# Decoder trunk: branch squares summed on VectorE, and the last output turned to rows inside the last product tiles

### What does this kernel compute?

```python
def run_trunk(h, ...):
    for l in range(DEPTH):                     # DEPTH = 2
        xn = rms_norm(h, W['g_pre_mix'][l])
        ...                                    # mixer or attention, and memory attention
        mixed = jnp.concatenate([o_mix, o_mem], axis=-1) @ w_out
        h = h + rms_norm(mixed, W['g_post_mix'][l])
        f = rms_norm(h, W['g_pre_ffn'][l]) @ W['w_ffn_in'][l]
        f = (jax.nn.silu(f[..., :D_FF]) * f[..., D_FF:]) @ W['w_ffn_out'][l]
        h = h + rms_norm(f, W['g_post_ffn'][l])
    return h, ...
```

### What does the change do?

1. Norms 1, 3, 5 and 7: the squares of tiles 0 to 6 are added by VectorE into one tile `sq_sum`; TensorE averages two tiles (`sq_sum` and the square of tile 7) in place of eight.
2. In the last product (second half, layer 1) TensorE turns tile `c` of the stream to rows at block 4 of the eleven blocks of product tile `c`, and tile `c - 1` of the branch output, already times its gain, at block 9. ScalarE copies both out.
3. Norm 7 is taken per row: the squares serve as weights against a single column of 1/1024, so that each token's mean comes out on its own partition; VectorE then scales and adds rows of 1024 columns (`scaled_rows`). The transposes of `h` at the end and `add_normed` are gone, and the stores are issued from SyncE's queue.

```diff
+        sq_sum = state[:, :, :, :].rearrange("p a c v -> p (a c v)")[:, 0:T]
+        def sq_tile(c):
+            return gate[:, c % 2, :] if c else sq_sum
...
+        h_tok, y_tok = at(A_XL, 4, D), at(A_XH, 4, D)
+        h_new, y_new = at(A_XL + 4 * D, 512), at(A_XH + 4 * D, 512)
...
+            for m in range(TP // P):                       # SyncE
+                sp.wait_ge(out_ready, m + 1)
+                sp.dma_start(O[0][0, m * P:(m + 1) * P, :], y_tok[:, m, :]).then_inc(y_stored, 16)
...
-            for m in range(TP // P):                       # GpSimd
-                pool.wait_ge(sm_pt, NT1 + 2 * (m + 1))
-                store(O[0][0, m * P:(m + 1) * P, :], y_tok[:, m, :])
...
+            def mean_of_sums(n):                           # TensorE
+                for m, (x, ready, count) in enumerate(((sq_sum, sq_added, KD - 2), (sq_tile(KD - 1), sq_made, KD))):
+                    pe.wait_ge(ready, count * (n // 2 + 1))
+                    for a in range(2):
+                        last = mm(banks[:, 6 + a, 0:HALF], const("mean"), x[:, a * HALF:(a + 1) * HALF], start=(m == 0), stop=(m == 1))
+                last.then_inc(ms_ready, 1)
...
                     project_parts(w, (c % 2) * P, x_parts, nk, new_x if c == 0 else None)
-                    if c >= 2:
-                        mean_square(norm, sq_y, c - 2)
-                for c in range(KD - 2, KD):
-                    mean_square(norm, sq_y, c)
+                mean_of_sums(norm)
...
+            def turn_tile(x, c):
+                for m in range(4):
+                    nc.tensor.transpose(banks[:, 6, m * P:(m + 1) * P], x[:, c, m * P:(m + 1) * P], ident)
+                i = c // 4
+                return mm(banks[hp(i), 7, 0:P], x[:, c, TP:T], ident, start=True, stop=True)
+            def turn_stream(c):
+                if c == 1:
+                    pe.wait_ge(h_out, 1)
+                elif c:
+                    pe.wait_ge(y_out, c - 1)
+                turn_tile(h, c).then_inc(h_turned, 1)
+            def turn_output(c):
+                pe.wait_ge(y_gained, c + 1)
+                pe.wait_ge(h_out, min(c + 2, KD))
+                if c == KD - 1:
+                    pe.wait_ge(y_out, c)
+                turn_tile(y, c).then_inc(y_turned, 1)
+            def mean_per_row():
+                col = const("mean")[:, 0:1]
+                pe.wait_ge(sq_added, (KD - 2) * 4)
+                pe.wait_ge(sq_made, KD * 4)
+                for m in range(6):
+                    out = banks[:, m, 511:512] if m < 4 else banks[hp(m - 4), 4, 511:512]
+                    tok = slice(m * P, (m + 1) * P) if m < 4 else slice(TP, T)
+                    for q, x in enumerate((sq_sum, sq_tile(KD - 1))):
+                        last = mm(out, x[:, tok], col, start=(q == 0), stop=(q == 1))
+                last.then_inc(ms_ready, 1)
...
-                        project_parts(take_parts(), 0, f_parts, HF, new_f=None if c else KF * l + half * HF)
-                        if half and c >= 2:
-                            mean_square(norm + 2, sq_f, c - 2)
+                        if l and half:
+                            project_parts(take_parts(), 0, f_parts, HF, new_f=new_f, beside={4: (lambda: turn_stream(c)), 9: (
+                                lambda: turn_output(c - 1) if c else None)})
+                        else:
+                            project_parts(take_parts(), 0, f_parts, HF, new_f=new_f)
+                if l:
+                    mean_per_row()
+                    turn_output(KD - 1)
+                else:
+                    mean_of_sums(norm + 2)
...
+            def tile_out(dst, dst_new, c, ready, out):     # ScalarE
+                act.wait_ge(ready, c + 1)
+                f(dst[:, :, c * P:(c + 1) * P], banks[:, 6, :].rearrange("p (m t) -> p m t", m=4), ACT.Copy)
+                f(dst_new[hp(c // 4), (c % 4) * P:(c % 4 + 1) * P], banks[hp(c // 4), 7, 0:P], ACT.Copy).then_inc(out, 1)
...
                         if half:
+                            if l:
+                                tile_out(h_tok, h_new, c, h_turned, h_out)
+                                if c:
+                                    tile_out(y_tok, y_new, c - 1, y_turned, y_out)
...
-                            square(sq_f, y, c)
+                            square_tile(c, norm // 2 + 1, y[:, c, :])
+                            if l:
+                                f(y[:, c, :], y[:, c, :], ACT.Copy, scale=vec[:, c, G_POST_F + l:G_POST_F + l + 1]).then_inc(y_gained, 1)
...
+                act.wait_ge(ms_ready, 8)
+                link(f(small[:, 40:45], banks[:, 0:5, 511], ACT.Ln, bias=const("eps")))
+                f(small[:, 48:53], small[:, 40:45], ACT.Exp, scale=-0.5).then_inc(rstd_ready, 1)
+                tile_out(y_tok, y_new, KD - 1, y_turned, y_out)
...
+            def scaled_rows():                             # VectorE
+                dve.wait_ge(rstd_ready, 8)
+                dve.wait_ge(y_out, KD)
+                dve.wait_ge(h_out, KD)
+                for m in range(TP // P):
+                    v.scalar_tensor_tensor(y_tok[:, m, :], y_tok[:, m, :], small[:, 48 + m:49 + m], h_tok[:, m, :],
+                                           ALU.mult, ALU.add).then_inc(out_ready, 1)
+                v.scalar_tensor_tensor(y_new, y_new, small[:, 52:53], h_new, ALU.mult, ALU.add).then_inc(out_ready, 1)
+            def add_squares(c, i):
+                if 1 <= c < KD - 1:
+                    dve.wait_ge(sq_made, KD * i + c + 1)
...
+                    v.tensor_tensor(sq_sum, sq_sum, sq_tile(c), ALU.add).then_inc(sq_added, 1)
...
-            add_normed(7, G_POST_F + 1)
+            scaled_rows()
```

More of the change, by code:

```diff
@@ L84 @@
 A_MASKP, A_MASKC, A_MASKN, A_VCLASS, A_V0, A_VS = 10368, 5504, 13440, 14592, 16640, 17664
-A_YT = 0
 ARENA = A_RSTD + 2 * T
@@ L252, in trunk @@
         h = at(A_H, KD, T)
-        sq_y, sq_h, sq_f = at(A_SQY, KD, T), at(A_SQH, KD, T), at(A_XH, KD, T)
+        sq_h = at(A_SQH, KD, T)
         y = at(A_Y, KD, T)
@@ L348, in trunk @@
         KT1, KT2, KT0 = 0, 1024, 2048
-        y_tok = at(A_YT, 4, D)
-        y_new = at(A_YT + 4 * D, D, parts=NS)
+        h_tok, y_tok = at(A_XL, 4, D), at(A_XH, 4, D)
+        h_new, y_new = at(A_XL + 4 * D, 512), at(A_XH + 4 * D, 512)
+        assert 4 * D + 512 <= BIG
         def mem_turns():
@@ L413, in trunk @@
         sq_ready, ms_ready, rstd_ready = [sem(n) for n in ("sq_ready", "ms_ready", "rstd_ready")]
+        sq_made, sq_added = sem("sq_made"), sem("sq_added")
+        h_turned, h_out, y_gained, y_turned, y_out, out_ready = [sem(n) for n in (
+            "h_turned", "h_out", "y_gained", "y_turned", "y_out", "out_ready")]
         xn_ready, xlast_ready, xlast_t, shift_ready = [sem(n) for n in (
@@ L421, in trunk @@
         kv_saved, kv_back, phase_a_stored = sem("kv_saved"), sem("kv_back"), sem("phase_a_stored")
-        out_done, slid_done = sem("out_done"), sem("slid_done")
+        out_done, slid_done, y_stored = sem("out_done"), sem("slid_done"), sem("y_stored")
         mkt_t, mkt_ready = sem("mkt_t"), sem("mkt_ready")
@@ L587, in _ @@
                     sp.dma_start(dst, src).then_inc(weights_in[n % RING], 16)
+            for m in range(TP // P):
+                sp.wait_ge(out_ready, m + 1)
+                sp.dma_start(O[0][0, m * P:(m + 1) * P, :], y_tok[:, m, :]).then_inc(y_stored, 16)
+            sp.wait_ge(out_ready, TP // P + 1)
+            for i in range(2):
+                sp.dma_start(O[1].rearrange("b t d -> (b t) d")[:, i * 512:(i + 1) * 512], y_new[hp(i)]).then_inc(y_stored, 16)
+            sp.wait_ge(y_stored, 16 * (TP // P + 2))
         @block.gpsimd
@@ L634, in _ @@
                     store_kv(O[10 + g][:, L - TS:L, k].rearrange("b t h d -> b t (h d)"), kv_new[:, k, g * 256:(g + 1) * 256])
-            for m in range(TP // P):
-                pool.wait_ge(sm_pt, NT1 + 2 * (m + 1))
-                store(O[0][0, m * P:(m + 1) * P, :], y_tok[:, m, :])
-            pool.wait_ge(sm_pt, NT1 + 10)
-            store(O[1].rearrange("b t d -> (b t) d"), y_new)
             pool.wait_ge(out_done, 16 * stores[0])
@@ L680, in mean_square @@
             def mean_square(n, src, k):
-                pe.wait_ge(sq_ready, KD * n + k + 1)
+                pe.wait_ge(sq_ready, KD * (n // 2) + k + 1)
                 for a in range(2):
@@ L698, in take_parts, with project_parts @@
                 return [w_parts[s % 2][j][:, 0:nk * w].rearrange("p (k n) -> p k n", k=nk) for j in range(2)]
-            def project_parts(w, c0, x, nk, new_x=None, new_f=None):
+            def project_parts(w, c0, x, nk, new_x=None, new_f=None, beside={}):
                 s = next_tile()
@@ L708, in project_parts @@
                         pe.wait_ge(f_ready, new_f + k + 1)
+                    if k in beside:
+                        beside[k]()
                     for m, (i, j) in enumerate(((0, 0), (1, 0), (0, 1))):
@@ L1262, in feed_forward @@
```

(43 more changed lines are left out.)

### What does the profiler show before the change?

One profiled execution on the slowest core, in us unless ns is written; L12 is line 12 of the kernel. 1 busy time (PEld: TensorE's weight loads), 2 busy tenths in 40 slices (PEclk: granted clock), 3 DMA queues, 4 the chain that ended last, 5 costly groups with the idle time before them and its releaser, 6 DMA issues.

```text
span 2000.7 us, 39700 instructions
## 1 busy us (share of the span) xinstructions
PE 1829.9 (91%) x18348; PEld 1677.0 (84%) x18348; DVE 790.2 (39%) x1122; ACT 604.3 (30%) x992; POOL 22.4 (1%) x37
## 2 busy tenths in 40 slices
PE   7999999879779899999999899677778999999995
PEld 6677789869769799999999799465538999999995
DVE  1556224455541454224432543525123444144422
ACT  4224034323252422122212421344535322222112
POOL 0000000010000000000000000100000000000000
PEclk9999999989969999999999899878988999999998
DMA  8221130001033153464413221241835222333211
GB/s 276 67 80 61 42 96 5 4 16 43 28 117 115 57 184 128 145 224 152 139 59 103 102 92 46 96 139 42 205 80 163 64 78 59 107 85 85 62 55 48
DMA packets 208821, 187.53 MB, mean 94 GB/s; under 512 B 13976, under 2 KB 199448, under 8 KB 207504
## 3 DMA queue, kind: packets, MB, share of 16 engines
q1 hardware_dynamic: 205440, 170.74, 28.0%
q0 software_dynamic: 3216, 14.26, 2.0%
HBM read 170.72 MB, written 41.13 MB: 106 GB/s over the span
## 4 chain that ended last, share of the span: by engine, by line
PE 62%; ACT 3%; DVE 3%; DMA 1%; issue 1%; POOL 0%; DVEq 0%; SPq 0%; POOLq 0%
PE banks L711 49%; PE banks L1246 3%; PE banks L684 2%; PE banks L1016 2%; ACT arena L1498 1%; PE banks L1204 1%; PE banks L1113 1%; PE banks L1173 1%; PE banks L1131 1%; PE banks L1078 0%; DMA out<-arena 0%; POOL out L626 0%; DVE arena_r L2049 0%; DVE arena L2073 0%; ACT arena_r L1632 0%
## 5 line engine op out<-in xcount | busy, mean ns | idle before, releaser
L711 PE MATMUL banks<-arena_r 128*128 128x288 f32 x7440 | 996.5, 296 | 13.3 <-DVE arena_r L2062 13.3
L711 PEld LDWEIGHTS banks<-arena_r 128*128 128x128 f32 x7440 | 990.1, 189 | 16.1 <-issue 13.4
L2049 DVE TENSOR_TENSOR arena_r<-ring,arena_r 128x2048 fp32r<-128x2048 f32 (+2 forms) x84 | 166.8, 1988 | 280.5 <-ACT arena_r L1632 280.5
L670 PE MATMUL banks<-arena,ring 128*128 128x288 f32 (+2 forms) x808 | 199.9, 409 | 0.9 <-ACT mkt L1368 0.7
L1632 ACT ACTIVATE arena_r<-ring 128x2048 fp32r<-128x2048 f32 (+2 forms) x84 | 139.9, 1668 | 195.9 <-PE banks L711 195.8
L670 PEld LDWEIGHTS banks<-arena,ring 128*128 128x128 f32 (+2 forms) x808 | 151.1, 187 | 48.9 <-issue 1.0
L1016 PE MATMUL banks<-consts,arena 128*128 128x128 f32 (+3 forms) x548 | 86.4, 303 | 62.6 <-DMA arena<-in_cache_mem 20.4
L1016 PEld LDWEIGHTS banks<-consts,arena 128*128 128x128 f32 (+3 forms) x548 | 65.6, 157 | 87.0 <-issue 30.1
L838 PE MATMUL banks<-arena 64*64 64x64 f32 x3312 | 112.9, 219 | 8.5 <-DVE arena L1852 3.2
L1322 ACT ACTIVATE arena<-banks 128x576 f32<-128x576 f32 (+1 forms) x77 | 49.8, 648 | 230.1 <-PE banks L670 113.5
L838 PEld LDWEIGHTS banks<-arena 64*64 64x64 f32 x3312 | 105.3, 135 | 12.3 <-DVE arena L1852 3.9
(11 more groups left out here) (217 smaller groups left out, 1416.6 us busy)
## 6 DMA issues: line engine op xcount, KB each, us to landing
ring<-in_w_ffn_in SPq DMA_DIRECT2D x88, 512.0 KB, 5.1
ring<-in_w_ffn_out SPq DMA_DIRECT2D x32, 704.0 KB, 4.6
out<-in_cache_win_g SPq DMA_DIRECT2D x16, 1016.0 KB, 7.4
ring<-in_a_w_in SPq DMA_DIRECT2D x10, 1024.0 KB, 5.0
arena<-in_cache_win_g SPq DMA_DIRECT2D x80, 128.0 KB, 6.7
arena<-in_cache_mem SPq DMA_DIRECT2D x16, 512.0 KB, 4.6
arena<-in_cache_win_g SPq DMA_DIRECT2D x16, 512.0 KB, 6.8
out<-in_cache_win_g SPq DMA_DIRECT2D x8, 1008.0 KB, 7.1
```

What stands on the lines that cost most here:

```text
L670: last = mm(banks[0:m, s + a, 0:HALF], w[0:parts, k, c0:c0 + m], x[0:parts, k, a * HALF:(a + 1) * HALF], start=(k == 0), stop=(k == nk - 1))
L711: last = mm(banks[:, s + a, 0:HALF], w[i][:, k, c0:c0 + P], x[j][:, k, a * HALF:(a + 1) * HALF], start=(k == 0 and m == 0), stop=(k == nk ...
L2049: last = v.tensor_tensor(lo, ring[:, n % RING, 0:nk * w], hi.bitcast(F32), ALU.subtract)
```

### What were the times without the change?

| what | us |
|---|---|
| median of 3 runs (1991.81 to 2005.24) | 1995.92 |
| the profiled execution's own time | 2002.46 |
| its span in the profile | 2000.7 |
| PE (TensorE matmul) busy | 1829.9 (91%) |
| DVE (VectorE) busy | 790.2 (39%) |
| ACT (ScalarE) busy | 604.3 (30%) |

### Did it help?

New time over old: 0.9889, so faster.

| | us |
|---|---|
| before, median of 4 runs (1990.26 to 2005.24) | 1993.87 |
| changed, median of 4 runs (1964.59 to 1977.36) | 1976.9 |
| ratio | 0.9889, 95% interval 0.9844 to 0.9933 |
| changed, the profiled execution's own time and its span | 1977.1, 1975.3 |
| predicted | 1975, range 1965 to 1988 |

What follows compares the result with a forecast made beforehand. The prediction took TensorE as the limit in the product phases. From the averaging calls -19.4 us, the turns +11.3 and the end -13.1 it summed -21.2 us to 1974.7 us, predicting 1975 us, range 1965 to 1988.

Steps and rivals of the forecast that it cites:

- averages off TensorE: In the four branch norms, five averaging calls of 0.97 us each go from between product tiles, saving 19.4 us.
- a shorter tail: After the last product, the end was to take 17.6 us instead of 30.7, 13.1 us less.
- the turns: Inside the last eight product tiles, fifteen turns of 0.75 us each were to add 11.3 us to TensorE.
- The adds on VectorE: In the branch norms, VectorE was said to have room for the added work beside a product tile's 8.80 us.
- Calls behind a norm's last tile: Removing these was to bring little; after the first feed-forward block the chain runs through ScalarE's weight split of 3.29 us.
- the four transposes: Within each turn in the last tiles, these were estimated at 0.45 us at full clock.
- the sample rows: Within each turn in the last tiles, the 64 sample rows were estimated at 0.3 us.
- The per-row means: In the tail, the means of the last norm were to take about 2.5 us.
- the last turn and its copies: In the tail, the last turn was put at 0.8 us and its copies at 1.0 us.
- The stores: At the very end, the last stores were to take about 6 us, against 8.0 us before.
- The rival: Turns wait for ScalarE's copies, TensorE stands some 3 us at each: adds 34 us, near 2009; slower by over 1%: 0.06.

### Why was the prediction right, and where its terms were off?

The prediction was 1975 us (1965 to 1988) and the kernel took 1976.9, with a ratio of 0.9889 (0.9844 to 0.9933). Its mechanism held: averages off TensorE, turns added to it, a shorter tail. The saving was 21.2 us in the prediction and 17.0 between the medians, 17.9 in the stages that the change touches. That the absolute time lies only 2 us off is in part luck: the prediction started from the 1995.92 us of three runs of the kernel before, and with a fourth run their median is 1993.87. The interval spans 0.99, so it stays open whether the change is worth more or less than 1%. One term, the turns, was mis-sized by 3.4 to 4 us, and in the tail several smaller ones nearly cancelled.

**The main cause of the gain is the averaging of squared tiles that TensorE no longer does between product tiles.** Five calls of 0.97 us per branch norm are gone. In the traces the branch product of the first layer fell from 58.59 to 54.10 us, the last product stage of its feed-forward block from 408.29 to 403.42, the branch product of the second layer from 33.11 to 27.65: 14.8 us in three stages. In the fourth the five calls are another 4.85 us, hidden in the traces under what else was changed there, 19.7 us in all. The prediction said 4 x 5 x 0.97 = 19.4 us. With the squares alone changed the kernel's ratio to the one before was 0.9875 (0.9794 to 0.9955, without the slowest of its four runs; the median of all four gives 0.9906); with the new end alone (turns inside the last tiles, norm per row) it was 0.9981 (0.995 to 1.0012). The adds on VectorE made TensorE wait for nothing between tiles, as predicted. Calls behind a norm's last tile were said to bring little, and so it was: after the first feed-forward block the chain goes through the weight split on ScalarE, 3.29 us, in both kernels, and TensorE's next product starts 12.32 us after its last one in both.

**The turns inside the last tiles.** The prediction had fifteen of these transposes to rows at 0.75 us, 11.3 us. This is the step that missed: a turn cost 0.98 us. The last product stage grew by 10.46 us although 4.85 us of averaging calls had left it, so the turns came with 15.3 us; some 0.6 of that is no cost of a turn: the same matmuls ran at two paces, 0.130 or 0.133 us each, and the slower one began 174 matmuls sooner here than before. With the stage at one pace in both the fifteen cost 14.7 us. A turn itself took 0.80 us on the chain (0.44 for the four transposes, as the estimate of 0.45 had it, and 0.36 for the sample rows, where 0.3 was put). The other 0.18 us a turn was not in the prediction at all. It is a fixed price of going back to the products: they take 0.18 to 0.20 us more behind a turn whether 12, 30, 36 or 66 of them follow, and TensorE's weight loads stand idle for 0.17 us there. An averaging call between tiles had no such price. Why the two differ is open.

**The tail.** Predicted 17.6 us in place of 30.7, measured 17.2. Inside it the terms moved against each other. The per-row means took 3.73 us and not 2.5: the granted clock over them was 0.56, while with the new end alone it was 0.87 and they took 2.48. From the means to the first row pass of VectorE it was 2.6 us for the last turn and its copies, where 1.8 was put: the turn took 1.7 us and not 0.8, at a granted clock of 0.50 (the 1.2 GHz level), and the copies 0.9. The stores took 3.7 us from the last pass to the end of the span, where about 6 was put from the 8.0 of before.

**The end as a whole is nearly neutral.** It saves 13.5 us in the tail and gives back 14.7 in the products; what is left comes from the last norm's five calls, which it also drops. With the matmuls of the last product stage at the same pace in both (0.1334 us each), that stage and the tail took 435.3 us with the squares alone changed (403.43 + 31.9) and 434.1 with the new end alone (418.13 + 16.0). This is in the prediction's sum (+11.3 - 13.1), but the prediction did not say what follows from it: that placing the turns inside the last tiles hides nothing. TensorE sets the pace in both places. With the turns behind the last product instead, and the rest of the change kept, the last products took 14.7 us less and the tail 15.3 us more, and the kernel took 1971.75 us, a ratio of 0.9868 (0.9821 to 0.9914) to the one before, which cannot be told from the changed kernel's.

**The rival**, that the turns would wait for ScalarE's copies and cost 3 us each, did not come: each of the fifteen turns took 0.80 us, and the copies (0.60 and 0.27 us) fell into the 4.2 to 5.0 us of products between two turns.

**What is not the change.** The two profiled spans differ by 25.4 us, 7.5 of them outside the touched stages, 5.68 before the first of these begins. Whoever had set the whole of the difference down to the change would have had a gain of 25 us to explain where 17.9 was its own. With the new end alone, and the first of these stages as before, it began 11.4 us earlier than in the kernel before (586.50 against 597.91), though nothing ahead of it was meant to be faster; and over ten runs that kernel was about 4 us faster than the one before, which its own stages account for (14.7 us less in the tail, 9.9 more in the last product stage). What makes these stretches differ between executions stays open.

### What carries over to other kernels?

Work that is inserted between the tiles of the engine that is the limit costs its full time, and it can cost something for the interruption too (0.18 us for each turn here, nothing for an averaging call at equal pace); it is hidden only if another engine does it. So take from the bounding engine what an idle one can do (here a sum of squares), and before moving a tail's work inward ask on which engine it runs. Compare traces stage by stage, with the count of matmuls per microsecond beside the granted clock, before a difference of spans is put down to an edit.

### What did the hardware show that was not expected?

- One and the same stream of 128x288 fp32r matmuls with their weight loads ran at two paces at a granted clock of 1.00: 386 to 387 in 50 us, or 376 to 378. A feed-forward stage of 3024 matmuls took 393.4 or 403.4 us for it. The second layer's stage was quick in the traces of the kernel before and of the changed kernel, up to the first averaging call or turn, and slow from there on; it was slow throughout with the squares alone changed, with the new end alone, and with the turns behind the last product. The first layer's stage was slow in four traces and quick, to its end, in that of the kernel with the turns behind the last product. What sets the pace at a stage's start was not tried. Single stages switching by 10 us would be enough for the scatter of runs of one kernel (1984.64 to 2007.23 us for the kernel before on one chip); that the stages did so in the runs without a profile is not shown. By the Trainium skill, "TensorE: Matmul & The Clock Gate", section on the back-to-back issue gap, an isolated matmul of N columns takes N/2.4 + 2.5 ns at full clock, which for 288 columns would be an estimated 122.5 ns; for streams with weight loads the section gives about 81 ns at 128 columns and 131 at 512. Here the spacing was 129 or 133 ns, and the measurement decides.
- A per-row mean by matmuls of a single column follows the clock: 24 instructions took 2.25 us at a granted clock of 1.00, 2.48 at 0.87 and 3.73 at 0.56. TensorE stood still for the same 1.6 us before them in the three traces; the level granted afterwards was not the same.
- Going from turns (four fp32 transposes and one fp32 matmul over 64 rows of tokens) back to fp32r products cost TensorE 0.18 us each time, and going from two plain fp32 averaging matmuls back to them cost nothing at equal pace.
- The granted clock rose while TensorE did nothing but transposes: at the end of the kernel before it was 0.54 over the first 3.60 us of them and 1.00 over the next 2.7 us.
